# Three background steps instead of two behind each gate product, and one gate block moved from pair 1 to pair 3 of every head group

## The chip, the cores and the metric

The kernel runs on one core of one Trainium2 chip, as one launch. The metric is the device time of that launch in microseconds (us), the median of several runs. TensorE runs the matrix products, VectorE (DVE) and ScalarE (ACT) the element-wise work, GpSimd (POOL) and SyncE (SP) issue most of the transfers. Each engine works through its own list of instructions in order and waits on semaphores of the others.

## What is computed

The reference is one transformer block with attention, a convolution branch and a gated feed-forward part, followed by a second block with a gated delta rule. Only the first part of the first block matters here. For 1024 tokens of width 1024 it computes:

```python
h = rms_norm(x, g_pre_mix)
z = h @ w_in                                  # q, k, v, glu_in, z_ga, z_gc side by side
q, k, v, glu_in, z_ga, z_gc = split(z, ...)
y_attn = dilated_attention_mixer(q, k, v, rel_bias_table, w_attn_out)   # 3 head groups of 8 heads
u = glu_in[:, :1024] * sigmoid(glu_in[:, 1024:])                        # with a bias
y_conv = pointwise(silu(layer_norm(depthwise_conv_31(u))))
merged = sigmoid(z_ga) * y_attn + sigmoid(z_gc) * y_conv
```

The attention of a head works on blocks of 128 queries against one or two blocks of 128 keys: scores, a bias, a softmax, and the weighted sum of v. The three head groups differ in dilation: in group 0 seven of eight query blocks see two key blocks, in group 1 every second one, in group 2 none.

## The kernel before, in words

A planner writes out the whole program as a list of steps; then each engine's program walks that list and takes from each step the instructions that are its own. So the order of the list is the order of every engine's queue. The method `first_mix_projections` plans the part in question. It is a foreground of matrix products, with a background of small steps between them.

**Foreground.** A product of 512 columns is 24 matmuls (8 row blocks of the weight, each as high times high, high times low, low times high, since each float32 operand is split into a high and a low part). A block of 128 weight columns gives two products, h0 and h1, one for each half of the tokens. For each of the three head groups g the order is: 8 `v` products; then for each of four pairs of heads two blocks (`q`, `k`); after pairs 1 and 3 a GLU chunk (`glu_gate`, `glu_up`, each h0 and h1); and after each pair so many gate blocks as the tuple `GATES_BEHIND` says (line 2547), by the function `gates` (lines 597 to 609). A gate product is evacuated by ACT with a sigmoid into a stage tile that POOL stores. `first_plan` lists the weights in the same order.

**Weights.** Each block is fetched by SP into one of three raw tiles, copied by ACT into its high part (`whi`, line 1863) and split by DVE into its low part (`wlo`, line 2085), into one of five pairs of tiles. `prefetch` keeps four blocks ahead. In the part in question a new block is fetched once per block, after the product h0, ahead of the background steps that follow it. So in DVE's queue the split stands before those steps, and it waits for ACT's copy, which stands in ACT's queue behind the evacuation of h0.

**Background.** `pump(n)` (lines 218 to 226) gives out n steps, in turn from two streams where both have work:

- attention: one generator per pair (`attend`, from line 704). Its first step, "bias", loads the bias. Then follow eleven steps a.0 to a.10: step a.t holds the score of query block t (two products on TensorE into two banks; on DVE bias and row maximum, the negated maximum and a copy; two exponentials on ACT), the transposes of block t-2 (TensorE, then one copy on ACT) and the weighing of block t-3 (TensorE, then one copy on DVE). The weighing is the product of that transposed block with v. The last step, "store", writes the result out.
- convolution: eleven steps c.0 to c.10 per channel chunk, each of three of the 31 taps (c.10 of one), all on DVE; two chunks per head group.

If a pair's q and k tiles are still held by the pair before the last, `next_slot` (line 232) pumps until they are free: steps given out so stand in the queues with no product between. At the end of a group, `while attention: self.pump()` (line 650) gives out all that is left of the last pair, again with no product between; then the next group's `v` products begin (after group 2: the last gate block).

In each step the order within ACT's queue is the exponentials of block t, then the copy of block t-2.

Of the kernel before, what the change touches and what calls it, by code (L numbers as in the profile page):

```python
# [150 lines left out]
class Plan:  # L151
# [342 lines left out]
    def first_mix_projections(self):  # L494
# [102 lines left out]
        def gates(name, slot, j):  # L597
            block = self.weights_take(name)
            for n in range(2):
                i, tile, stage_free = stage.next()  # L600
                b, st = self.project("gate", "gate", HALF, self.column_terms(block, h, KD, slice(n * HALF, (n + 1) * HALF)),
                                     [block.ready, h_ready], act=1, tile=tile[:, :], free=stage_free, out=f"out_stage{i}",
                                     target=s["gates"][slot, j, :, n * HALF:(n + 1) * HALF])
                self.release(b, st.act_done)
                stage.free[i] = [self.count(f"out_stage{i}", 16)]
                if n:
                    self.weights_done(block, st.full)
                self.prefetch()
                self.pump(2)

        glu(0, 1)
        free = latest(fulls, x_read, ("first_act", self.counts["first_act"]), ("first_dve", self.counts["first_dve"]))
# [5 lines left out]
        for g in range(NG):  # L618
# [12 lines left out]
            for pair in range(NH // 2):  # L631
                i, (q, k), qk_free = self.next_slot(qk)
                for name, dst, scale in (("q", q, HD ** -0.5), ("k", k, 1.0)):
                    block = self.weights_take(name)
                    for n in range(2):
                        b, st = self.project("qk", "qk", HALF, self.column_terms(block, h, KD, slice(n * HALF, (n + 1) * HALF)),
                                             [block.ready, h_ready], act=1, scale=scale, free=qk_free)
                        st["dst"], st["src"] = class_order(dst, st.y, g, n)
                        self.release(b, st.act_done)
                        if n:  # L640
                            self.weights_done(block, st.full)
                        self.prefetch()
                        self.pump(2)
                qk.free[i] = None
                attention.append(self.attend(g, pair, q, k, v_sb, [st.act_done, v_ready], (qk, i)))
                if pair % 2:
                    glu(2 + 2 * g + pair // 2)
                for name, slot, j in gates_behind(g, pair):
                    gates(name, slot, j)
            while attention:  # L650
                self.pump()
            v_free = self.total(*[f"bank{b}" for b in range(8)])
        gates(*GATES[-1])
        self.setup_context()
        self.finish_background()
# [1888 lines left out]


GATES = [(name, slot, j) for j in range(KD) for slot, name in enumerate(("gate_attn", "gate_conv"))]
GATES_BEHIND = (0, 1, 1, 3)


def gates_behind(g, pair):  # L2550
    at = sum(GATES_BEHIND) * g + sum(GATES_BEHIND[:pair])
    return GATES[at:at + GATES_BEHIND[pair]]

# [135 lines left out]
```

## Time and profile before

| | |
|---|---|
| time, median of 3 runs | 4500.47 us (4500.44 to 4508.01) |
| the profiled execution's own time | 4504.68 us |
| its span, first to last instruction | 4502.9 us |
| mean granted clock of TensorE in it | 0.92 of full |
| busy: TensorE, DVE, ACT, POOL | 3906.7, 2039.4, 1238.5, 349.2 us |
| the part in question | the first 1138 us of the span |

All rows that are used are from that one profiled execution. A row of grouped instructions ends with the engine's idle time just before them and with what ended it; a row of the timeline gives start, length, engine, line, and in brackets the idle time before it. A row of a table by stretches gives start and end, length, the busy time of TensorE's matmuls, its weight loads, DVE, ACT and POOL (with the number of instructions), TensorE's granted clock (1.00 is 2.4 GHz, 0.50 would be 1.2 GHz throughout), the busy share of the DMA engines and GB/s.

### The profile page before, as it was taken

Reading aid. Unit: us, or ns where it says so; the run is one execution under the profiler, and the core shown is the slowest. Engines: PE = TensorE matmul, PEld = TensorE weight load, DVE = VectorE, ACT = ScalarE, POOL = GpSimd, SP = SyncE. Lnnn points to the kernel's source line nnn. Section 1 sums busy time; section 2 is a strip of 40 time slices with the busy share of each in tenths; the row PEclk is TensorE's granted clock in tenths of the full one; section 3 lists DMA queues with packets and bytes.
Section 4 is the critical chain, followed back from the end, with each engine's and each line's share of the span. In section 5 each row is a group of like instructions: output and inputs, shape, how many; then the busy total and the mean of one; then the engine's idle time right before and its main releaser. Section 6 shows DMA issues by size and latency. Waiting matters only on the chain.

```text
span 4502.9 us, 47572 instructions
## 1 busy us (share of the span) xinstructions
PE 3906.7 (87%) x19519; PEld 3232.7 (72%) x19519; DVE 2039.4 (45%) x3405; ACT 1238.5 (28%) x1911; POOL 349.2 (8%) x404
## 2 busy tenths in 40 slices
PE   7699998998498899999995996688987679999997
PEld 5577876877277788878784775578886468877875
DVE  5555254255454432433334544444455444444542
ACT  3133233233323322322223221212211222233321
POOL 1000000000000000000000000333332000000000
PEclk9889989899799999999997996799999789999998
DMA  4411112121254444434333212100001332234332
GB/s 109 81 56 55 48 51 62 44 59 46 90 181 138 157 126 123 139 116 130 97 103 112 75 64 79 59 20 20 20 10 41 111 107 80 85 108 122 102 94 70
DMA packets 419259, 381.45 MB, mean 85 GB/s; under 512 B 15854, under 2 KB 344291, under 8 KB 419044
## 3 DMA queue, kind: packets, MB, share of 16 engines
q1 hardware_dynamic: 395732, 301.65, 22.3%
q0 software_dynamic: 23312, 76.77, 5.7%
q8 instruction: 155, 2.54, 0.2%
q14 instruction: 60, 0.49, 0.0%
HBM read 323.63 MB, written 54.72 MB: 84 GB/s over the span
## 4 chain that ended last, share of the span: by engine, by line
PE 53%; DVE 10%; DMA 5%; ACT 3%; issue 2%; POOL 2%; POOLq 0%; SPq 0%; DVEq 0%; ACTq 0%
PE bank L1664 31%; PE bank L1745 13%; PE bank L1669 8%; DMA x<-scratch_x 2%; POOL C L1650 1%; DVE x L2257 1%; PE bank L1675 1%; DVE acc L2319 1%; DVE wlo L2085 1%; DMA x<-in_x_dram 1%; DVE bank L2254 1%; ACT whi L1863 1%; DVE T L2432 1%; DMA conv<-scratch_conv 0%; DVE A L2412 0%
## 5 line engine op out<-in xcount | busy, mean ns | idle before, releaser
L2085 DVE TENSOR_TENSOR wlo<-raw,whi 128x1024 fp32r<-128x1024 f32 (+1 forms) x421 | 504.1, 1202 | 1026.0 <-ACT whi L1863 1025.0
L1664 PE MATMUL bank<-half_hi,whi 128*128 128x512 f32 x1664 | 666.4, 401 | 30.9 <-DVE wlo L2085 16.7
L1664 PE MATMUL bank<-half_hi,wlo 128*128 128x512 f32 x1664 | 662.2, 398 | 0.0
L1664 PE MATMUL bank<-half_lo,whi 128*128 128x512 f32 x1664 | 661.3, 397 | 0.0
L1863 ACT ACTIVATE whi<-raw 128x1024 fp32r<-128x1024 f32 (+1 forms) x421 | 433.4, 1035 | 597.9 <-PE bank L1745 290.7
L1664 PE MATMUL bank<-h_hi,whi 128*128 128x512 f32 x1024 | 416.4, 407 | 3.0 <-DVE h_lo L2211 1.6
L1664 PE MATMUL bank<-h_hi,wlo 128*128 128x512 f32 x1024 | 410.0, 400 | 0.0
L1664 PE MATMUL bank<-h_lo,whi 128*128 128x512 f32 x1024 | 408.6, 399 | 0.0
L1664 PEld LDWEIGHTS bank<-half_hi,whi 128*128 128x128 f32 x1664 | 316.7, 190 | 105.4 <-DVE wlo L2085 18.1
L1664 PEld LDWEIGHTS bank<-half_lo,whi 128*128 128x128 f32 x1664 | 316.6, 190 | 73.8 <-issue 0.5
L1664 PEld LDWEIGHTS bank<-half_hi,wlo 128*128 128x128 f32 x1664 | 315.7, 190 | 71.9
L2152 DVE SCALAR_TENSOR_TENSOR conv<-u,vec,conv 128x1024 f32<-128x1024 f32 x240 | 307.9, 1283 | 6.3
L1745 PE MATMUL bank<-whi,a_hi 128*128 128x512 f32 x704 | 282.2, 401 | 12.5 <-issue 12.5
L1745 PE MATMUL bank<-whi,a_lo 128*128 128x512 f32 x704 | 279.5, 397 | 0.0
L1745 PE MATMUL bank<-wlo,a_hi 128*128 128x512 f32 x704 | 279.4, 397 | 0.0
L1664 PEld LDWEIGHTS bank<-h_hi,whi 128*128 128x128 f32 x1024 | 198.5, 194 | 47.8 <-issue 3.4
L1664 PEld LDWEIGHTS bank<-h_hi,wlo 128*128 128x128 f32 x1024 | 197.1, 193 | 44.4
L1664 PEld LDWEIGHTS bank<-h_lo,whi 128*128 128x128 f32 x1024 | 197.9, 193 | 42.0
L1745 PEld LDWEIGHTS bank<-whi,a_hi 128*128 128x128 f32 x704 | 133.1, 189 | 44.1 <-issue 13.4
L1664 PE MATMUL bank<-v,turned 128*128 128x65 f32 x560 | 102.7, 336 | 64.9 <-ACT turned L1920 64.4
L1745 PEld LDWEIGHTS bank<-wlo,a_hi 128*128 128x128 f32 x704 | 133.1, 189 | 32.3
L1745 PEld LDWEIGHTS bank<-whi,a_lo 128*128 128x128 f32 x704 | 133.2, 189 | 30.9
(359 smaller groups left out, 5863.1 us busy)
## 6 DMA issues: line engine op xcount, KB each, us to landing
raw<-in_w_in_dram SPq DMA_DIRECT2D x92, 512.0 KB, 3.9
raw<-in_w_ffn_in_dram SPq DMA_DIRECT2D x88, 512.0 KB, 5.4
raw<-in_w_up_dram SPq DMA_DIRECT2D x88, 512.0 KB, 3.8
raw<-in_w_mod_dram SPq DMA_DIRECT2D x48, 512.0 KB, 3.9
raw<-in_w_ffn_out_dram SPq DMA_DIRECT2D x44, 512.0 KB, 3.8
raw<-in_w_down_dram SPq DMA_DIRECT2D x44, 512.0 KB, 3.4
scratch_x<-x POOLq DMA_DIRECT2D x24, 512.0 KB, 3.0
x<-scratch_x SPq DMA_DIRECT2D x24, 512.0 KB, 3.8
```

Of the source, the lines that this page charges most:

```text
L1650: pool.tensor_tensor(st.m["C"][:, :, :], st.m["L"][:, :, :], st.level, ALU.mult).then_inc(sems[f"{st.sem}_pool"], 1)
L1664: done = pe.matmul(out, lhsT, rhs, start=n == 0, stop=n == len(terms) - 1)
L1669: done = pe.matmul(bank[:, h * P:(h + 1) * P], lhsT, rhs, start=True, stop=True)
L1675: done = pe.transpose(bank[:width, n * P:n * P + rows], piece, ident[:rows, :rows])
L1745: done = pe.matmul(st.banks[t][:, :], a, b, start=st.first and n == 0, stop=st.last and n == len(terms) - 1)
L1863: act.activation(st.hi, st.raw, ACT.Copy).then_inc(sems["weight_act"], 1)
L2085: dve.tensor_tensor(st.lo, st.raw, st.hi.bitcast(F32), ALU.subtract).then_inc(sems["weight_dve"], 1)
L2152: dve.scalar_tensor_tensor(st.acc, src, weight, st.acc, ALU.mult, ALU.add).then_inc(done, 1)
L2254: dve.scalar_tensor_tensor(bank[:, :], bank[:, :], inv, st.gain[:, cols], ALU.mult, ALU.mult).then_inc(done, 1)
L2257: dve.tensor_tensor(st.x[:, cols], st.x[:, cols], bank[:, :], ALU.add).then_inc(done, 1)
L2319: dve.scalar_tensor_tensor(st.acc, src, weight, st.acc, ALU.mult, ALU.add).then_inc(done, 1)
L2432: dve.tensor_tensor(x, x, st.banks[n][:, :], ALU.subtract).then_inc(done, 1)
```

## The change

```diff
@@ gates(name, slot, j), in first_mix_projections @@
                 if n:
                     self.weights_done(block, st.full)
                 self.prefetch()
-                self.pump(2)
+                self.pump(3)
@@ module level @@
-GATES_BEHIND = (0, 1, 1, 3)
+GATES_BEHIND = (0, 0, 1, 4)
```

Behind each gate product three background steps are given out instead of two. The first gate block of each group goes from behind pair 1 to behind pair 3, so pairs 2 and 3 have one and four gate blocks behind them instead of one and three. The amount of work of each kind stays the same. The steps are counted out below for group 1, from the text of both kernels; a line is a product and what stands behind it up to the next. "!" marks steps given out with no product between them and the ones before. S is a store of the convolution, U a store of the attention, B a bias load. Two stretches of each group change: A, from the end of pair 1's GLU chunk to the first q product of pair 3; and B, from the end of pair 3's GLU chunk to the first product after the group.

```
     before                                     after
A    glu_up h1  a.9 c.0                         glu_up h1  a.9 c.0 ! a.10 c.1 U
     gate h0    a.10 c.1
     gate h1    U c.2
     q h0       B c.3                           q h0       c.2 B
     q h1       a.0 c.4                         q h1       c.3 a.0
     k h0       a.1 c.5                         k h0       c.4 a.1
     k h1       a.2 c.6                         k h1       c.5 a.2
     gate h0    a.3 c.7                         gate h0    c.6 a.3 c.7
     gate h1    a.4 c.8 ! a.5 c.9 a.6 c.10      gate h1    a.4 c.8 a.5 ! c.9 a.6 c.10
                S a.7 a.8 a.9 a.10 U                       S a.7 a.8 a.9 a.10 U
B    glu_up h1  c.0 a.9                         glu_up h1  c.0 a.9
     gate h0    c.1 a.10                        gate h0    c.1 a.10 c.2
     gate h1    c.2 U                           gate h1    U c.3 B
     gate h0    c.3 B                           gate h0    c.4 a.0 c.5
     gate h1    c.4 a.0                         gate h1    a.1 c.6 a.2
     gate h0    c.5 a.1                         gate h0    c.7 a.3 c.8
     gate h1    c.6 a.2 ! c.7 a.3 c.8 a.4       gate h1    a.4 c.9 a.5
                c.9 a.5 c.10 S a.6 a.7          gate h0    c.10 S a.6 a.7
                a.8 a.9 a.10 U                  gate h1    a.8 a.9 a.10 ! U
```

Groups 0 and 2 have the same pattern, except that in A of group 0 the pair 0 is two steps further behind (a.7 where a.9 stands above).

## Rows read from the trace of the kernel before

**Rows 1.** The page: busy time of each engine.

```profile
PE 3906.7 (87%) x19519; PEld 3232.7 (72%) x19519; DVE 2039.4 (45%) x3405; ACT 1238.5 (28%) x1911; POOL 349.2 (8%) x404
```

**Rows 2.** Groups of instructions from 0 to 1138 us: weighings and transposes on TensorE.

```profile
L1664 PE MATMUL bank<-v,turned 128*128 128x65 f32 x560 | 102.7, 336 | 64.9 <-ACT turned L1920 64.4
...
L1675 PE MATMUL bank<-ident,scores 128*128 128x128 f32 x280 | 61.2, 336 | 33.1 <-ACT scores L1915 33.1
```

**Rows 3.** Stretches: uncovered attention at the end of A and B, groups 0, 1, 2.

```profile
307.80:332.70 24.90, 21.32 (x97) 18.04 (x97) 13.18 (x43) 11.29 (x20) 1.08 (x2) 0.57 0.12 43
433.80:469.80 36.00, 26.39 (x114) 20.80 (x115) 26.47 (x64) 14.33 (x26) 1.08 (x2) 0.56 0.10 34
653.40:673.90 20.50, 15.28 (x80) 12.39 (x79) 14.06 (x38) 7.46 (x16) 1.08 (x2) 0.65 0.10 39
776.50:810.80 34.30, 21.70 (x96) 16.82 (x97) 25.68 (x64) 12.94 (x26) 1.08 (x2) 0.59 0.10 36
989.10:1006.00 16.90, 10.32 (x57) 8.20 (x57) 13.66 (x38) 6.39 (x16) 1.08 (x2) 0.65 0.12 48
1101.60:1124.90 23.30, 14.51 (x74) 11.19 (x73) 19.24 (x54) 9.31 (x23) 1.08 (x2) 0.61 0.09 35
```

**Rows 4.** Stretches of two attention steps behind a product: group 0, group 2.

```profile
238.30:242.50 4.20, 4.20 (x34) 3.28 (x33) 3.06 (x14) 1.68 (x4) 0.00 (x0) 1.00 0.00 0
912.10:915.00 2.90, 2.52 (x22) 1.97 (x21) 1.70 (x13) 2.35 (x6) 0.00 (x0) 1.00 0.00 0
```

**Rows 5.** Whole stretches A and B, in turn, of groups 0, 1, 2.

```profile
253.70:332.70 79.00, 75.42 (x364) 61.12 (x363) 56.21 (x102) 29.33 (x47) 4.70 (x8) 0.87 0.21 64
397.10:469.80 72.70, 63.09 (x286) 50.24 (x285) 53.38 (x93) 25.30 (x40) 5.77 (x10) 0.78 0.21 69
603.40:673.90 70.50, 65.28 (x313) 51.90 (x311) 53.64 (x94) 26.93 (x42) 6.66 (x11) 0.90 0.23 72
740.20:810.80 70.60, 58.00 (x265) 45.86 (x264) 52.58 (x93) 23.91 (x40) 7.72 (x13) 0.80 0.22 71
940.40:1006.00 65.60, 59.02 (x283) 46.84 (x281) 52.54 (x94) 25.00 (x42) 4.70 (x8) 0.91 0.25 75
1066.20:1124.90 58.70, 49.91 (x236) 39.54 (x233) 49.75 (x92) 20.68 (x39) 5.78 (x10) 0.85 0.20 66
```

**Rows 6.** Stretches of one product: after that wait, without a wait, after a group's end.

```profile
563.60:571.00 7.40, 7.40 (x28) 5.68 (x28) 0.29 (x1) 0.01 (x1) 0.00 (x0) 0.77 0.00 1
752.90:758.40 5.50, 5.50 (x26) 4.51 (x25) 4.37 (x5) 0.60 (x1) 3.36 (x5) 1.00 0.44 144
469.80:475.60 5.80, 5.80 (x22) 5.41 (x22) 1.43 (x2) 0.00 (x0) 1.98 (x3) 0.82 0.59 142
```

**Rows 7.** Timeline of DVE, group 1: score, copy, convolution, score; last tap; split.

```profile
649.00 0.41 DVE L2163 CUSTOM_DVE_ANT_0 scores<-bank,bias 128x256 f32<-128x256 f32 x1
...
649.95 0.29 DVE L2172 COPY uo<-bank 128x130 f32<-128x130 f32 x1
650.15 3.92 DVE L2152 SCALAR_TENSOR_TENSOR conv<-u,vec,conv 128x1024 f32<-128x1024 f32 x3
654.02 0.29 DVE L2163 CUSTOM_DVE_ANT_0 scores<-bank,bias 128x128 f32<-128x128 f32 x1
...
665.01 1.28 DVE L2152 SCALAR_TENSOR_TENSOR conv<-u,vec,conv 128x1024 f32<-128x1024 f32 x1
...
773.40 1.23 DVE L2085 TENSOR_TENSOR wlo<-raw,whi 128x1024 fp32r<-128x1024 f32 x1 [3.55 <-ACT whi L1863]
```

**Rows 8.** Timeline of ACT in B of group 1: between two gate products.

```profile
769.82 0.69 ACT L1915 ACTIVATE scores<-scores,astat 128x128 f32<-128x128 f32 x2 [3.86 <-DVE astat L2166]
770.53 1.28 ACT L1899 ACT_TABLE_LOAD   x1
771.82 0.60 ACT L1899 ACTIVATE stage<-bank 128x512 f32<-128x512 f32 x1
```

**Rows 9.** Timeline of PE, group 1: a weighing after two steps behind one product.

```profile
562.70 1.11 PE L1664 MATMUL bank<-v,turned 128*128 128x65 f32 x8 [3.18 <-ACT turned L1920]
```

## The prediction

> **What bounds the kernel now.** I read the page first: TensorE is busy 87% of the span and DVE 45% [rows 1], so anything that only moves work about must win or lose in TensorE's waits. The groups by line come next. In the first 1138 us TensorE waits 64.9 us before the weighings, nearly all for ACT's copy of the transposes, and 33.1 us before the transposes, for the exponentials [rows 2]. Almost all else in that part is products back to back. The third view is a table by stretches: where attention is given out without a product to cover it, TensorE is at 0.56 to 0.65 of its clock [rows 3]. The three stretches at the ends of the groups last 36.0, 34.3 and 23.3 us, the three inside the groups 24.9, 20.5 and 16.9 us. The same steps cost little behind products. Behind a product two steps with two key blocks take 4.2 us of TensorE, two with one block 2.9 us, 0.4 us of it a wait [rows 4]; added up by block sizes, a.2 to a.10 need some 15.4, 12.9 and 9.8 us. The ends of the groups thus waste about 20.6, 21.4 and 13.5 us, 55 us together, and that is what the change can reach.
>
> The fourth view shows what it may run into. In the stretches A and B DVE alone is busy 50 to 56 us of 59 to 79 [rows 5]. Both convolution chunks of a group are worked off there. In A of group 1 DVE idles 17 us of 70.5; take 11.2 us of product away and that is gone but for the waits that it can't avoid. So I read A and B by DVE's queue.
>
> **Part 1, steps without cost.** The sum of products, steps, splits and transfers doesn't change. Removing a gate block takes two products of 5.5 us [rows 6] and their turn-over, 11.2 us, out of A, and puts the same into B. The three gate stores and the bias load that POOL passes come in the same order and well ahead of their users: in B of group 1 the bias is issued about 757 us and used at 766 us at the earliest. SP's fetches stay four blocks ahead. I cost these at nothing; a late bias would add its lateness once per pair to DVE's queue.
>
> **Part 2, stretch A loses its cover.** Durations on DVE, start to start: a score with two key blocks 0.95 us (with one, by its instructions, 0.70 us), a copy of a weighing 0.20 us, a convolution step 3.85 us, a split 1.15 us, the overlap of 0.08 us with what follows taken off [rows 7]. In group 1 the last tap of A starts at 665.0 and ends at 666.2 us [rows 7]. After the change DVE's queue from the first split of A (613.2 us: two weighings, q h0, its evacuation and ACT's copy after 603.4 us) is: three splits 3.5, eight full convolution steps 30.8, the last tap 1.2, seven scores 5.7, four copies 0.8. To this come two waits for ACT, since a split follows a score: DVE's score ends, then ACT runs two exponentials, a copy, a table load, the gate's sigmoid and the high part before DVE may split. The row shows 3.55 us of DVE idle for that chain [rows 7, 8]; with the copy of block t-2 I take 3.85 us, and 2.6 us behind a k product, whose evacuation needs no table. Sum 48.4 us, so the last tap ends at 661.6 us, 4.6 us earlier than before, and what follows it is the same as before. TensorE has given up 11.2 us of cover and the end moves by only 4.6. The same sum gives 4.5 us in group 0 and 4.0 us in group 2. A becomes shorter by 13 us in the three groups, where 33.6 us of products left it: **20.5 us are lost**.
>
> **Part 3, stretch B gains cover.** Group 1, walked from 740.2 us. Up to product h1 of the first gate nothing changes. Then DVE has c.1 to c.3, a split and c.4 ahead of score 0, which ends at 766.8, with its exponentials at 767.5; TensorE asks for transpose 0 at 765.5 and waits 2 us. Scores 1 and 2 end at 771.6 and 776.2. The copy of block 0 stands behind the exponentials of block 2, so weighing 0 starts at 777.3 instead of 774.9. DVE idles 3.85 us to the split at 780.0. Weighing 1 waits for exponential 3 (to 787.5, 1.7 us), weighing 2 for exponential 4 behind c.8 (to 791.8, 2.1 us). After such a wait the clock falls: a wait of 3.18 us before a weighing is followed by a product at 0.77 of the clock that takes 7.40 us for 5.50 [rows 6, 9], 1.6 us more than with the usual turn-over. So product h0 of the last gate ends at 799.5. Its split, the last tap and score 6 come behind it, weighing 4 starts at 805.2 (2.8 us waited), product h1 ends at 812.9, and three steps follow without a product between, with 3.7 us. The next v product starts at 816.5 us instead of 810.8: B grows by 5.7 us while a block of 11.2 us came into it, a gain of 5.5 us. By the same walk weighings 2 and 4 start at 450.4 and 465.1 us in group 0 and B ends at 477.5, 7.7 us later than before; in group 2, whose last gate has no split behind h0, at 1116.3 and 1127.1, with the end at 1136.2, 11.3 us later. The first product of the next stage then starts warm: before, the first 5.8 us of group 1's v products ran at 0.82 of the clock [rows 6], which is 1.0 us lost, and 1.1 and 1.2 us by the same reading in the others. B together: 24.7 minus 3.3, **21.4 us longer**, for 33.6 us of products taken in.
>
> **A rule weighed.** Every set in B now holds both a sigmoid and exponentials, so I count ten table loads in B of group 1 where there are five: 15 more in the kernel. The row shows a load of 1.28 us and the sigmoid's start 1.31 us after the exponentials' end, so nothing but the load lies between [rows 8]. Loads go out as soon as ACT is free, and only those in the chain of part 2 are on the path; they are in the 3.55 us. The Trainium skill, "ScalarE: Activation LUTs", section "What ACT_TABLE_LOAD costs", puts a switch at 1283 ns for the load and some 1380 ns of drain. The trace agrees on the load and shows no drain. By the rule, as an estimate, the sum would be 15 times 1.38 us, up to 20.7 us, worse.
>
> **The sum.** -13.0 in A and +21.4 in B: +8.4 us. The profiled execution of 4504.7 us would take 4513 us; the median lies 4.2 us under that execution, so 4509 us. For this kernel a measurement can tell about 0.2%, 9 us, from no change: the forecast is "no change, a little on the slow side".
>
> **Bounds.** Not in the trace before is a product after waits of 1.7 to 2.1 us in two steps close to each other. It costs between nothing and 1.9 us, the difference of the two product rows [rows 6]. The walk has two such products per group that reach the end, so 0 to 11 us in all; I took 1.6 each, nearest to the row. The second unknown is the 3.85 us wait of DVE: two per B, one or two per A. If it were nothing because ACT's high part comes ahead, A and B would each end some 4 to 6 us earlier per group, 24 us together.
>
> **Rivals.**
>
> *It works as meant (faster).* DVE's lag is made up behind the products, and TensorE's own work sets the end. Then B takes in 11.2 us and gives back the waste of the ends, 55 us and 3.3 us of cold starts; new waits remain where a set holds two or three steps. The nearest rows are three such sets per group with 3.2 us, 3 us and 1 us and two cold products, 10.4 us per group [rows 6, 9]. A loses the cover of a.10 alone (1 us in groups 1 and 2, 4 us in group 0). Sum: -58 + 31 + 6 = -21 us, 4479 us. For it: the ends' waste is real [rows 3]. Against: DVE's 50 to 54 us in B [rows 5] and the splits that wait for ACT [rows 7]. It decides if DVE reaches score 4 of B before TensorE reaches its transpose.
>
> *The clock stays down (slower).* The mechanism is in B and at the end of A: TensorE waits about 2 us in each of four to five successive sets, and if the granted clock then doesn't come back between them, each product there runs like the 7.40 us row. In the walk three products per B are counted as warm that stand between such waits, and one per A: four products with 1.6 us in three groups, 19 us, of which those that DVE covers anyway (about half) cost nothing. Forecast plus 10 us: 4519 us. It decides when waits of 2 us and less are followed by products at a clock under 0.9. For it: the uncovered stretches stay at 0.56 to 0.65 although TensorE is busy most of them [rows 3]. Against: after a wait of 3.18 us half of the next product is at full clock again [rows 6, 9].
>
> *ACT is slower than its rows* (the rule above, on the path): up to 4529 us. Nothing in the rows speaks for it.
>
> **How the numbers follow.** Forecast 0.50, with its own range 4500 to 4516; the faster rival 0.22; the slower one 0.26; the rule 0.02. The forecast lies at the upper edge of "within 0.2%" (4491.5 to 4509.5), so I put a bit more than two thirds of its chance inside and the rest above. Faster than by 0.2%: 0.19, nearly all of the first rival. Slower: 0.26 + 0.02 + 0.12 = 0.40. Within: 0.41. The range goes down to 4486, the bound without DVE's waits before the splits (4509 minus 24), which leaves out the better part of the faster rival (about 0.13), and up to 4524, past the slower rival by half of its own charge, which leaves out about 0.07.
>
> **What the profile after would show.** Right: TensorE without a stretch at the ends of the groups, the last weighings directly ahead of the next v products; B of 80, 76 and 70 us and A of 74.5, 66 and 61.6 us; waits of 1.5 to 3 us before weighings 1, 2 and 4 of each B, ended by ACT's copy; DVE idle 3 to 5 us before the splits in B, ended by ACT's high part; about 15 more table loads. Wrong: if A shortens by 9 us or more per group, DVE wasn't the pace there; if weighing 2 of B doesn't wait, the walk of part 3 has DVE too late; if the products between waits show 5.5 us each, the clock isn't charged; and if the new ends still hold uncovered steps, the count of steps is wrong.

## The result, and the profile after

The changed kernel takes 4515.99 us (median; 4510.60 to 4520.88) where the kernel before takes 4501.74 us in the same session (4500.44 to 4508.01): a ratio of 1.0029, 95% interval 1.0016 to 1.0042. A second session of the same pair gave 1.0024 (1.0015 to 1.0033). So it is 10 to 14 us slower, just past the 0.2% that a measurement can tell from no change. The forecast was +8.4 us. Its profiled execution took 4520.52 us, near the upper end of its runs, with a span of 4518.7 us and a mean granted clock of 0.92, as before. The page's busy rows [rows 1] are now:

```profile
PE 3913.5 (87%) x19519; PEld 3235.7 (72%) x19519; DVE 2038.0 (45%) x3405; ACT 1255.9 (28%) x1925; POOL 349.1 (8%) x404
```

The work is the same but for 14 more instructions on ACT, all table loads. The table by stretches, A and B in turn of groups 0, 1 and 2, has the columns of [rows 5]:

```profile
258.40:331.00 72.60, 64.83 (x314) 52.13 (x315) 54.81 (x101) 24.71 (x42) 3.63 (x6) 0.86 0.18 55
395.60:475.10 79.50, 68.98 (x335) 54.86 (x333) 54.31 (x94) 33.64 (x48) 6.85 (x12) 0.91 0.24 77
609.30:675.20 65.90, 57.56 (x265) 44.94 (x263) 52.29 (x93) 24.59 (x39) 5.59 (x9) 0.82 0.20 61
742.70:819.00 76.30, 65.43 (x313) 51.75 (x311) 53.53 (x94) 32.48 (x48) 8.81 (x15) 0.91 0.25 80
949.00:1010.60 61.60, 49.46 (x234) 38.56 (x233) 51.24 (x93) 22.68 (x39) 3.57 (x6) 0.86 0.20 63
1072.20:1141.20 69.00, 60.18 (x283) 47.67 (x281) 50.82 (x93) 28.09 (x46) 6.85 (x12) 0.90 0.20 64
```

Against [rows 5], A is shorter by 6.4, 4.6 and 3.9 us (worked out at hundredths of a us, 14.9 together, for 33.6 us of products taken out) and B longer by 6.8, 5.7 and 10.3 us (22.8 together, for 33.6 us taken in). The first product after each group starts warm (behind group 0 at a granted clock of 1.00 where it was 0.82) and the three together are 2.8 us shorter. That makes +5.1 us. The profiled spans differ by 15.8 us; the rest lies outside A and B and is taken up below.

The groups of instructions from 0 to 1154 us, which answer to [rows 2]:

```profile
L1664 PE MATMUL bank<-v,turned 128*128 128x65 f32 x560 | 94.1, 314 | 74.7 <-ACT turned L1920 74.2
L1675 PE MATMUL bank<-ident,scores 128*128 128x128 f32 x280 | 56.0, 312 | 34.6 <-ACT scores L1915 34.6
L1915 ACT ACT_TABLE_LOAD x33 | 42.3, 1283 | 0.6
L1899 ACT ACT_TABLE_LOAD x21 | 26.9, 1283 | 0.4
```

The steps themselves got cheaper: the weighings' busy time fell from 102.7 to 94.1 us and that of the transposes from 61.2 to 56.0, and the granted clock of B, 0.78, 0.80 and 0.85 before, is 0.91, 0.91 and 0.90, since the steps now stand between products. But TensorE waits 74.7 us before the weighings where it waited 64.9. The end of the group is covered, and the wait has moved in between the products. The timeline of TensorE in B of group 1 shows where:

```profile
770.10 0.44 PE L1675 MATMUL bank<-ident,scores 128*128 128x128 f32 x2 [2.18 <-ACT scores L1915]
...
779.67 0.66 PE L1664 MATMUL bank<-v,turned 128*128 128x65 f32 x4 [0.82 <-ACT turned L1920]
...
789.94 1.10 PE L1664 MATMUL bank<-v,turned 128*128 128x65 f32 x8 [3.26 <-ACT turned L1920]
...
794.23 1.12 PE L1664 MATMUL bank<-v,turned 128*128 128x65 f32 x4 [1.46 <-ACT turned L1920]
...
808.06 0.68 PE L1664 MATMUL bank<-v,turned 128*128 128x65 f32 x4 [2.85 <-ACT turned L1920]
```

ACT is named as the releaser, but it isn't the late one. DVE's timeline in the same stretch, its splits (with a first one at 743.37 us that doesn't wait):

```profile
750.66 1.22 DVE L2085 TENSOR_TENSOR wlo<-raw,whi 128x1024 fp32r<-128x1024 f32 x1 [2.51 <-ACT whi L1863]
763.63 1.22 DVE L2085 TENSOR_TENSOR wlo<-raw,whi 128x1024 fp32r<-128x1024 f32 x1
782.51 1.23 DVE L2085 TENSOR_TENSOR wlo<-raw,whi 128x1024 fp32r<-128x1024 f32 x1 [3.81 <-ACT whi L1863]
803.97 1.23 DVE L2085 TENSOR_TENSOR wlo<-raw,whi 128x1024 fp32r<-128x1024 f32 x1 [5.54 <-ACT whi L1863]
```

And ACT's, ahead of the last of these splits:

```profile
798.21 0.91 ACT L1915 ACTIVATE scores<-scores,astat 128x256 f32<-128x256 f32 x2 [4.03 <-DVE astat L2166]
799.02 0.57 ACT L1920 ACTIVATE turned<-bank 128x512 f32<-128x512 f32 x1
799.61 1.28 ACT L1899 ACT_TABLE_LOAD   x1
802.39 0.60 ACT L1899 ACTIVATE stage<-bank 128x512 f32<-128x512 f32 x1 [1.50 <-PE bank L1664]
802.89 1.05 ACT L1863 ACTIVATE whi<-raw 128x1024 fp32r<-128x1024 f32 x1
```

The chain goes round in a ring: ACT's exponentials wait 4.03 us for DVE's score, DVE then stands still for 5.54 us with convolution and the next scores behind the split, the split waits for ACT's high part, that one stands behind the gate's sigmoid, the sigmoid waits for TensorE's product, and TensorE's next weighing waits 2.85 us for the exponentials that DVE let come late.

### The profile page after: what moved, and what is told of

Read it like the earlier page. It is cut to its first block, busy times and chain, and to the rows that moved or that the text cites. A ratio compares the mean times of both kernels' runs of the same rounds, so it can differ in the third digit from the quotient of the medians.

```text
span 4518.7 us, 47600 instructions
## 1 busy us (share of the span) xinstructions
PE 3913.5 (87%) x19519; PEld 3235.7 (72%) x19519; DVE 2038.0 (45%) x3405; ACT 1255.9 (28%) x1925; POOL 349.1 (8%) x404
## 4 chain that ended last, share of the span: by engine, by line
PE 68%; DVE 16%; DMA 6%; ACT 4%; issue 3%; POOL 2%; POOLq 0%; SPq 0%; DVEq 0%; ACTq 0%
PE bank L1664 45%; PE bank L1745 12%; PE bank L1669 8%; DVE conv L2152 4%; DMA x<-scratch_x 2%; DVE wlo L2085 1%; PE bank L1675 1%; POOL C L1650 1%; ACT whi L1863 1%; DMA raw<-in_w_in_dram 1%; DVE x L2257 1%; DVE acc L2319 1%; DMA x<-in_x_dram 1%; DVE scores L2163 1%; DVE bank L2254 1%
## 5 line engine op out<-in xcount | busy, mean ns | idle before, releaser
L1664 PE MATMUL bank<-h_hi,whi 128*128 128x512 f32 x1024 | 427.5, 417 | 3.0 <-DVE h_lo L2211 1.6
L1664 PE MATMUL bank<-v,turned 128*128 128x65 f32 x560 | 94.1, 314 | 74.7 <-ACT turned L1920 74.2
```

The source lines that it names most:

```text
L1664: done = pe.matmul(out, lhsT, rhs, start=n == 0, stop=n == len(terms) - 1)
```

## The experiments

Three theories stood at the start, and a fourth came up after the first late split. **Theory 1**: DVE's queue, convolution steps and splits that wait for ACT in one row, sets the pace of A and B; dense steps then only move the wait. **Theory 2**: TensorE's clock, which falls after each wait, eats the gain. **Theory 3**: the added table loads lie on the path. **Theory 4**: a split that stands ahead of the steps costs the same wherever it stands, so moving it is worth the same in both kernels. All ratios below are to the kernel before in the same session; lengths of A and B are read from the one profiled execution of each kernel, between the same products. What lies behind the part in question is the same work in all of them, and yet takes 3364 to 3383 us in these executions, so the lengths say more about the change than the whole times do.

| kernel | time, us | ratio (95%) | A, groups 0, 1, 2 | B, groups 0, 1, 2 |
|---|---|---|---|---|
| before | 4501.7 to 4506.4 | 1 | 79.0, 70.5, 65.6 | 72.7, 70.6, 58.7 |
| changed, first session | 4515.99 | 1.0029 (1.0016 to 1.0042) | 72.6, 65.9, 61.7 | 79.5, 76.3, 69.0 |
| changed, second session | 4516.92 | 1.0024 (1.0015 to 1.0033) | 72.9, 65.9, 61.7 | 81.0, 76.5, 68.9 |
| three steps alone | 4495.75 | 0.9974 (0.9963 to 0.9984) | 79.6, 66.9, 64.2 | 70.3, 68.0, 56.7 |
| gate block alone | 4509.37 | 1.0009 (1.0001 to 1.0018) | 73.2, 65.9, 61.7 | 76.5, 75.7, 63.4 |
| changed, gates' splits late | 4466.21 | 0.9919 (0.9906 to 0.9931) | 64.5, 62.0, 57.7 | 66.1, 65.0, 66.5 |
| three steps, gates' splits late | 4468.16 | 0.9922 (0.9909 to 0.9935) | 68.7, 68.3, 62.9 | 63.1, 59.4, 55.2 |
| before, gates' splits late | 4492.87 | 0.9975 (0.9965 to 0.9984) | 74.4, 70.5, 65.5 | 68.5, 66.4, 58.4 |
| before, a third of the taps | 4434.16 | 0.9847 (0.9833 to 0.9861) | 67.4, 65.6, 60.5 | 63.0, 57.9, 51.0 |
| changed, a third of the taps | 4410.83 | 0.9792 (0.9780 to 0.9805) | 58.4, 53.8, 49.7 | 68.6, 65.6, 59.1 |
| changed, chunk deferred | 4509.75 | 1.0008 (0.9999 to 1.0018) | 73.3, 65.9, 61.7 | 76.8, 74.1, 68.9 |
| changed, splits late, chunk deferred | 4487.95 | 0.9965 (0.9952 to 0.9978) | 64.6, 62.0, 57.7 | 70.8, 71.4, 63.4 |
| changed, all splits late | 4439.49 | 0.9852 (0.9835 to 0.9868) | 64.5, 61.1, 56.9 | 66.3, 66.6, 62.4 |
| before, all splits late | 4467.60 | 0.9922 (0.9908 to 0.9935) | 75.9, 70.5, 65.5 | 68.6, 66.4, 58.3 |

### The two halves of the change, and the change again

Three steps alone, and then the gate block alone:

```diff
@@ gates @@
-                self.pump(2)
+                self.pump(3)
```

```diff
@@ module level @@
-GATES_BEHIND = (0, 1, 1, 3)
+GATES_BEHIND = (0, 0, 1, 4)
```

> Only the first half of the change: three background steps behind each gate product, gate blocks where they were before (0, 1, 1, 3). Theory 1 (DVE's in-order queue of convolution, splits and scores paces A and B): A keeps its cover and moves little (-1 us per group). In B the extra steps are given out behind the three gates, and what is left over, c.10 and a.6 to a.10, takes about 13 us; B of about 69, 65 and 60 us against 72.7, 70.6 and 58.7 before. Sum about -11 us, 4490 us. Theory 2 (the density itself costs: waits in sets of two steps cool TensorE's clock): slower than before, 4505 to 4512 us, with products between the waits at 7 us and more.

> Only the second half: the gate block of pair 1 goes behind pair 3, two steps behind each gate product as before. Theory 1: A falls as in the full change (by about 5 us per group, DVE's queue holds it), B grows by some 3 to 4 us per group since the uncovered end shortens from a.2 to a.5; sum about -3 us, 4498 us, no change that can be told. So the two halves would not add up: -11 and -3 alone, +14 together. Theory 2 (density costs): the moved block alone takes uncovered steps away and gains 10 us or more, 4490 us or less.

> The changed kernel itself once more, beside the others on the same chip: 4511 to 4520 us. The profiled execution was already 3.6 us late at the first v product, ahead of anything that the change touches; if that is chance, this profile begins like the one of before, and A and B have the same lengths as in the first profile (72.6, 65.9, 61.7 and 79.5, 76.3, 69.0 us).

Three steps behind a gate product, without the move, are a gain: 0.26%, 10.7 us. The gate block alone comes out level: 2.9 us slower by medians, 0.09%, where 3 us faster was expected and neither can be told from no change. A gives 14.3 us back and B takes 13.6. The two don't add up: -10.7 and +2.9 make -8, and together they are +10.5 in that session. On top of three steps, the moved block takes only 10.5 us off A (79.6, 66.9, 64.2 to 72.6, 65.9, 61.7, of 33.6 us of products taken out) and puts 29.8 us into B (70.3, 68.0, 56.7 to 79.5, 76.3, 69.0). So the moved block does the damage, once the steps are dense. The rows of group 1 for three steps alone, A and B:

```profile
603.00:670.00 67.00, 63.56 (x314) 50.71 (x312) 53.70 (x94) 26.95 (x42) 6.67 (x11) 0.94 0.24 75
736.20:804.20 68.00, 58.26 (x265) 46.23 (x263) 52.51 (x93) 26.47 (x42) 7.73 (x13) 0.81 0.23 74
```

In that A TensorE is busy 63.56 of 67.0 us at 0.94, while the changed kernel's A has two products less, 57.56 us busy, and lasts only 1.1 us less. That is what a stretch looks like whose pace another engine sets.

### The split moved behind the steps

```diff
@@ gates @@
-                self.prefetch()
-                self.pump(3)
+                self.pump(3)
+                self.prefetch()
```

The fetch, ACT's high part and DVE's split of the next block come behind the background steps of each gate product instead of ahead of them. The same edit was made to the kernel before (with `pump(2)`) and to three steps alone.

> The full change, but in the gate products the next weight block is fetched behind the three background steps instead of ahead of them, so the split stands last in DVE's queue of that set and ACT's high part behind its exponentials. Theory 1: DVE's waits for ACT ahead of splits (3.8 and 5.5 us in B of group 1, 3.9 us in A) go; the chains behind them end 8 us earlier per B and 4 us per A, 25 to 35 us together: 4480 to 4491 us, faster than before. Theory 2 (clock) and a theory 3 (the 14 additional table loads, 18 us of ACT, are what costs) both expect 4510 to 4516 us, as the number of loads and of steps per set stays.

> The kernel before with one edit: behind gate products the next weight block is fetched after the two background steps, not ahead of them. Theory 1 (DVE's queue, and its waits for ACT ahead of splits, pace A and B, the more so the denser the steps): before has three such waits of 2.5 to 3.6 us per B and two of about 2 us per A, and some of them lie in slack; gain 12 to 24 us, 4482 to 4494 us, so clearly less than the 51 us that the same edit gave the changed kernel. Then with splits last the change itself would be worth 15 us or more. Theory 4 (the place of the split is worth the same in any kernel, some 45 us, and the change costs 10 us in either): 4455 to 4462 us.

> Three steps behind each gate product, gate blocks where they were before, split behind the steps. Theory 1: the half that gained (11 us) and the split that no longer waits add up, A keeps its cover; the moved gate block bought nothing in B where three steps are given out, so this is as fast as the full change with late splits or faster, 4455 to 4468 us. Theory 4: 4450 us.

In the changed kernel it is worth 50.7 us, more than expected, and the result beats the kernel before by 0.8%. In the kernel before it is worth 12.7 us, so theory 4 falls. The changed kernel with late splits has the same 14 extra table loads (x33 and x21 in its groups), the same steps and the same stores as without; that takes theory 3 away as the cause. A and B of group 1, then all splits in that B:

```profile
582.20:644.30 62.10, 54.54 (x266) 43.01 (x264) 52.20 (x93) 24.59 (x39) 5.60 (x9) 0.87 0.21 65
712.00:777.00 65.00, 61.07 (x313) 48.85 (x311) 53.71 (x94) 32.45 (x48) 8.80 (x15) 0.97 0.29 94
```

```profile
712.74 1.22 DVE L2085 TENSOR_TENSOR wlo<-raw,whi 128x1024 fp32r<-128x1024 f32 x1
...
725.31 1.22 DVE L2085 TENSOR_TENSOR wlo<-raw,whi 128x1024 fp32r<-128x1024 f32 x1
...
739.79 1.22 DVE L2085 TENSOR_TENSOR wlo<-raw,whi 128x1024 fp32r<-128x1024 f32 x1
...
755.22 1.22 DVE L2085 TENSOR_TENSOR wlo<-raw,whi 128x1024 fp32r<-128x1024 f32 x1
...
770.23 1.23 DVE L2085 TENSOR_TENSOR wlo<-raw,whi 128x1024 fp32r<-128x1024 f32 x1 [1.52 <-ACT whi L1863]
```

DVE has the same 53.7 us of work and waits for ACT once, for 1.5 us, after the last tap. The 11.9 us of idle time before the splits (2.51, 3.81 and 5.54) are gone but for this, and B is 11.3 us shorter. By the profiled executions 43.2 of the 50.7 us lie in A and B (45.1 against the second session's profile). The edit moves SP's fetch and ACT's copy along with the split, so one might credit those. But in no A or B of the changed kernel does ACT's copy wait as much as 0.2 us, for a transfer or anything else, and ACT's exponentials in B of group 1 wait for DVE, up to 5.5 us, not for the end of the copy; DVE's waits before the splits are all for that copy. Three steps alone with late splits come out the same as the full change with late splits (4468.2 and 4466.2 us), so the place of the gate block no longer matters: what harm it did went with the split ahead of DVE's ready work.

### A light convolution

```diff
@@ convolve @@
-            taps = range(lo, min(lo + 3, TAPS))
+            taps = range(lo, lo + 1)
```

Of the three taps of a convolution step two are left out, in the kernel before and in the changed one; all waits, loads and steps stay.

> The kernel before with one tap in each convolution step instead of three (two thirds of the taps left out): DVE's convolution step takes 1.28 instead of 3.85 us, nothing else changes. It is the base of the next one. Theory 1: the uncovered ends shorten by 5 to 12 us per stretch: about 4445 us.

> The changed kernel with the same two thirds of the taps left out. Theory 1 (DVE's load): with 28 us less of DVE work per stretch the change no longer costs 10 to 14 us; against the base with light convolution it is level or faster, -15 to +3 us. Theory 2 or 3 (clock or table loads, which stay): 8 us or more slower than its base, as with the full convolution.

Here the change is a gain of 23.3 us by medians, more than the 15 us at most that were expected. Of the 26 us between the two profiled executions only some 14 lie where the change acts: A is 31.6 us shorter, B 21.4 longer, the first products 4.1 shorter. The other 13 lie behind the part in question, where the edits change nothing, so the nearness to the 21 us of the rival "works as meant" is at least in part luck. What the light taps alter is A, which gives back 31.6 of 33.6 us where it gave 14.9. B still grows about as much (21.4 for 22.8), since B of the kernel before becomes shorter by as much with light taps. A and B of group 1 of the changed kernel with light taps, and its splits in B that wait:

```profile
551.40:605.20 53.80, 50.08 (x265) 39.64 (x263) 27.17 (x73) 24.73 (x39) 5.59 (x9) 0.98 0.23 74
673.10:738.80 65.70, 62.00 (x314) 49.71 (x312) 28.38 (x74) 32.47 (x48) 8.80 (x15) 0.95 0.28 93
```

```profile
681.14 1.23 DVE L2085 TENSOR_TENSOR wlo<-raw,whi 128x1024 fp32r<-128x1024 f32 x1 [5.16 <-ACT whi L1863]
...
693.03 1.23 DVE L2085 TENSOR_TENSOR wlo<-raw,whi 128x1024 fp32r<-128x1024 f32 x1 [6.76 <-ACT whi L1863]
...
705.90 1.23 DVE L2085 TENSOR_TENSOR wlo<-raw,whi 128x1024 fp32r<-128x1024 f32 x1 [4.62 <-ACT whi L1863]
...
722.70 1.22 DVE L2085 TENSOR_TENSOR wlo<-raw,whi 128x1024 fp32r<-128x1024 f32 x1 [6.84 <-ACT whi L1863]
```

The waits of TensorE in B of group 1 (total, times, the longest one), of the changed kernel, then of the changed kernel with light taps, then with the gates' splits late:

```profile
PE bank L1664 <- ACT turned L1920: 8.7, 5, 3.3
PE bank L1675 <- ACT scores L1915: 2.2, 1, 2.2
```

```profile
PE bank L1664 <- ACT turned L1920: 3.7, 3, 2.9
```

```profile
PE bank L1664 <- ACT turned L1920: 3.8, 3, 3.1
```

With light taps DVE waits 23.4 us before these four splits, twice as long as in the changed kernel, and yet TensorE waits 3.7 us in that B instead of 10.9. The 2.9 us that are left stand behind the last split. So the waits of the splits cost little by themselves; they cost when DVE has a backlog. Together the two experiments show theory 1 in both its parts: take DVE's work away, or take its waits away, and the change is a gain, of some 14 us in the one and 25 us in the other by A, B and the first products (23 and 27 us by medians). Table loads and steps are the same in both, and the clock rises with the waits gone (0.95 and 0.97 in B of group 1, where it was 0.91): theory 3 falls, and theory 2 is a consequence, not the cause.

### A convolution chunk put off to the next group

```diff
-                        convolution.append(self.convolve(j, i, up, acc, st.dve_done))
+                        (later if j >= 2 and j < 2 * NG and j % 2 else convolution).append(...)
...
         for g in range(NG):
             blocks = [self.weights_take("v") for _ in range(4)]
+            convolution += later
+            later.clear()
```

> The changed kernel, with the convolution chunk that pair 3's GLU brings in groups 0 and 1 given out behind the next group's v products instead of in stretch B; group 2 is unchanged. Theory 1 (DVE's queue with the convolution steps in it sets B's pace): B of groups 0 and 1, 79.5 and 76.3 us in the changed kernel, falls by 8 to 12 us each, toward the 68.6 and 65.6 us that B had with a light convolution; B of group 2 stays within 1 us of 69.0; the whole kernel comes 12 to 25 us under the changed kernel, 4492 to 4504 us where the kernel before has 4504. Theory 2 (clock) and theory 3 (table loads on the path): waits between ACT and TensorE are the same in number, and three attention steps instead of two now stand behind each product, so B of groups 0 and 1 stays at 76 us or more and the kernel within 8 us of 4516.

> The changed kernel with the gates' fetch and split behind the background steps, and with the convolution chunk of pair 3's GLU of groups 0 and 1 given out behind the next group's v products. Theory 1: the late split has taken most of DVE's queue off the path in B already (66.1 and 65.0 us in groups 0 and 1), so the deferral adds less than in the changed kernel, 0 to 8 us; the kernel at 4458 to 4467 us. If the convolution itself and not the splits were what is left on the path, B of groups 0 and 1 would fall by another 5 us or more each and the kernel to 4456 us or less.

B of groups 0 and 1 fell by 2.7 and 2.2 us where theory 1 gave 8 to 12 (that of group 2, without the edit, by 0.1), and the whole kernel by 6.2 us against the changed kernel's median, where 12 to 25 stood. With late splits it became some 21 us slower, not 0 to 8 faster. Both expectations missed; for the first, what theories 2 and 3 gave came true in the time (within 8 us of 4516) and in B of group 0 (76 us or more), not in B of group 1. The edit does more than it says: `pump` takes in turn from two streams, and with one of them empty three attention steps of one pair follow each other. The timeline of TensorE in B of group 1 (changed kernel, chunk deferred; its lines are two further down):

```profile
755.39 0.44 PE L1677 MATMUL bank<-ident,scores 128*128 128x128 f32 x2 [2.98 <-ACT scores L1917]
...
759.52 1.12 PE L1677 MATMUL bank<-ident,scores 128*128 128x128 f32 x4 [2.53 <-ACT scores L1917]
...
773.73 0.66 PE L1666 MATMUL bank<-v,turned 128*128 128x65 f32 x4 [1.65 <-ACT turned L1922]
...
786.96 1.11 PE L1666 MATMUL bank<-v,turned 128*128 128x65 f32 x8 [1.55 <-ACT turned L1922]
```

Step a.3 transposes the block whose exponentials step a.1 asked for just before, so each pair of steps waits for its own chain, 8.7 us in all, and the last three products of B have nothing behind them. This can't tell theory 1 from its rivals. It shows that the convolution steps also space the attention steps out.

### All splits late

```diff
@@ glu, gates, and the q and k products: each time @@
-                    self.prefetch()
-                    self.pump(2)
+                    self.pump(2)
+                    self.prefetch()
```

In the gates of the changed kernel it is `pump(3)`, in the kernel before `pump(2)`.

> The changed kernel with the fetch and split of the next weight block placed behind the background steps everywhere: gate, GLU, q and k products. Theory 1: the remaining splits that stand ahead of convolution and attention steps in DVE's queue wait for ACT's high part behind each q, k and GLU product too, though these have no table load in their chain; A, which has q and k products of pair 2 inside it, falls by another 2 to 5 us per group from 64.5, 62.0 and 57.7 us; the kernel comes 5 to 25 us under the version with the gates' splits late alone, 4445 to 4465 us. Rival: the place of the split matters behind gate products alone, since only there the sigmoid's table load stands between the exponentials and the high part: A and B stay within 1.5 us, the kernel at 4462 to 4474 us. A second rival, slower: a split placed late comes too late for its own product, and TensorE waits before it; then waits ended by DVE's low part appear before q and k products and the kernel is over 4474 us.

> The kernel before with the fetch and split of the next weight block placed behind the background steps of every gate, GLU, q and k product; two steps behind a gate product and (0, 1, 1, 3) as before. With the changed kernel this edit gave 4439.5 us. If the change is worth what it was worth with the gates' splits late alone (4492.9 without it, 4466.2 with it, 27 us), this kernel comes at 4462 to 4470 us, and its stretches outside A and B are shorter than in the kernel before by about as much as in the changed kernel (k products of pair 1 in group 0 9 us, the products of pair 3 some 3 to 5 us per group), while the ends of the groups keep their uncovered steps. Rival: with every split late, DVE is off the path also where attention is given out two by two, and the change has nothing left to gain: 4445 us or less.

This is the fastest kernel of the study: 4439.5 us, 1.5% under the kernel before. It is also below the 4445 to 4465 us that were expected, and for another reason: the time was expected from A, 2 to 5 us per group, and A gained 0, 0.9 and 0.8 us. It came from stretches that the argument had left alone: the product k h1 of pair 1 in group 0 starts 28.0 us after k h0, where it was 37.4, and the way from the first q product of pair 3 to the last of its GLU chunk is 5.1, 3.0 and 4.9 us shorter than with the gates' splits late alone. In group 0 TensorE waits there for the first transpose that it needs, once:

```profile
215.01 0.69 PE L1675 MATMUL bank<-ident,scores 128*128 128x128 f32 x2 [28.44 <-ACT scores L1915]
```

```profile
207.60 0.69 PE L1675 MATMUL bank<-ident,scores 128*128 128x128 f32 x2 [20.76 <-ACT scores L1915]
```

The first row is of the kernel before, the second of the changed kernel with all splits late. DVE's backlog sets this way too: with light taps, and the splits where they were, k h1 starts 13.9 us after k h0 in both kernels. The same edit without the change gives 4467.6 us, so the change is worth 28 us by medians there, as expected. The late split also has a price, which the second rival named: before the first v product TensorE now waits 9.0 us for a split, where it waited 1.2 us:

```profile
99.57 0.79 PE L1664 MATMUL bank<-whi,h_hi 128*128 128x512 f32 x1 [9.02 <-DVE wlo L2085]
```

Leaving the split ahead of the steps in the first GLU chunk alone might bring most of these 8 us back, as an estimate from the two waits; that wasn't run.

## Why the prediction was right where it was

**What bounds it.** That A and B are paced by DVE's queue was the step on which the forecast stood, against "works as meant", and the late splits show it for A and B of the changed kernel, the light convolution above all for A.

**Part 1.** Holds. In no A or B of the changed kernel's profile does TensorE, DVE or ACT wait 0.2 us or more for a store, a fetch or a bias.

**Part 2.** 74.5, 66 and 61.6 us forecast, 72.6, 65.9 and 61.7 measured. Group 0 was 1.9 us too long, the others within 0.1. -13.0 stood for -14.9. The two waits of DVE priced at 2.6 and 3.85 us show as 2.52 and 3.82 us in A of group 1.

**Part 3.** 80, 76 and 70 us forecast, 79.5, 76.3 and 69.0 measured: +24.7 stood for +22.8. Taken from the end of the GLU chunk (2.4 us later than before), the walk of group 1 holds nearly to the instruction: weighing 0 at 777.2 (forecast 777.3), the split at 780.1 (780.0), weighing 2 at 791.8 (791.8), product h0 of the last gate to its end at 799.9 (799.5), weighing 4 at 805.6 (805.2), the next v product at 816.6 (816.5). Weighing 1 starts when it was forecast too (787.5), but TensorE waits 3.26 us for it where 1.7 stood, and 1.46 us for weighing 2 where 2.1 stood. The warm start after the groups was worth 2.8 us for the 3.3 forecast.

**The cold products.** Two per B were charged, three came. Stretches of one product each, behind waits of 2.18, 0.82, 1.46 (just after one of 3.26) and 2.85 us:

```profile
770.30:777.60 7.30, 7.30 (x28) 5.57 (x26) 7.12 (x12) 3.83 (x5) 0.55 (x1) 0.77 0.09 36
780.10:785.90 5.80, 5.80 (x29) 4.52 (x27) 3.36 (x3) 3.65 (x4) 0.54 (x1) 1.00 0.25 86
795.10:802.40 7.30, 7.30 (x28) 5.63 (x28) 3.26 (x9) 2.68 (x5) 0.00 (x0) 0.78 0.01 2
808.50:815.90 7.40, 7.40 (x28) 5.93 (x28) 0.29 (x1) 2.37 (x4) 0.00 (x0) 0.77 0.15 61
```

The first one, behind the transpose, wasn't charged: it runs at 0.77 behind 2.18 us, and the slower rival, which decides from waits of 2 us and less, was near to being right there. It didn't move the end, since DVE's split (782.51 us in its row, 780.1 on the scale above) came when it was forecast: DVE's queue covered it.

**A rule weighed.** 15 more loads were counted, 14 came. No drain shows here either: in B of group 1 two exponentials end at 770.04, the load runs from 770.06 to 771.34 and the sigmoid starts at 771.36 us. The Trainium skill, "ScalarE: Activation LUTs", section "What ACT_TABLE_LOAD costs", has some 1380 ns of drain per switch, which these rows don't agree with. The version with late splits keeps all 14 loads and is 51 us faster.

**The sum.** A, B and the first products came to +5.1 us in the profiled execution, where 8.4 stood: 3.3 us too much. What the sum lacked is the time outside A and B. In the profiled execution the stretches between them grew by 5.4 us, the first 254 us, which the change doesn't touch, by 4.7 us, and all that comes behind the part by 0.6. In the second session's profiled execution (13.6 us longer than that of before) the first 254 us were as before; A, B and the first products gave +7.0, the stretches between them about 3, and 3.7 us lay behind the part. So the forecast put nothing where 10.7 and 6.6 us came, and that its total is as near as it is to the measured 10 to 14 us is in part luck: the mechanism in A and B is shown, the rest isn't explained by it. The stretches between A and B of groups 1 and 2, in the kernel before and then in the changed one:

```profile
673.90:740.20 66.30, 60.72 (x284) 47.73 (x284) 12.96 (x59) 21.71 (x36) 3.94 (x6) 0.93 0.12 37
...
1006.00:1066.20 60.20, 55.88 (x266) 44.11 (x266) 11.71 (x59) 20.46 (x36) 1.94 (x3) 0.96 0.12 34
```

```profile
675.20:742.70 67.50, 61.92 (x284) 48.88 (x284) 12.96 (x60) 21.72 (x36) 3.94 (x6) 0.90 0.12 36
...
1010.60:1072.20 61.60, 57.27 (x266) 45.29 (x266) 11.70 (x59) 20.45 (x36) 1.94 (x3) 0.92 0.14 38
```

The instructions and the waits are the same (5.58 us each time in group 1, 4.32 and 4.33 in group 2, length less TensorE's busy time), and TensorE's busy time is 1.2 and 1.4 us longer at a granted clock of 0.90 and 0.92 instead of 0.93 and 0.96. Why the clock is lower there stays open. In the second session's execution the same stretch of group 1 was 60.6 us from first q to last GLU product as before (60.7), and that of group 2 1.6 us longer, so part of it is chance.

**The bounds.** DVE's wait before a split was put at 3.85 us twice per B. The rows show 3.81 and 5.54 us, with 2.51 us before an earlier one: the last split waits for product h0 itself, which the prices hadn't in them, though the walk put that product's end right. The bound "nothing, if the high part comes ahead" was worked out as 24 us; late splits took 50.7 us off. Of these 43.2 us lie in A and B by the profiled executions, so the bound was too small there as well. The likely reason, not measured apart, is that the waits also hold up the steps behind them, which makes weighings wait, and cold products follow: in B of group 1 TensorE's waits fall from 10.9 to 3.8 us and its clock rises from 0.91 to 0.97.

**Still open.** The rest of the kernel, behind the part in question, takes 3364 to 3383 us in the profiled executions of this study without an edit in it (3371.9 and 3375.0 in the two of the changed kernel). Of the some 21 us that the deferral loses with late splits, 14 lie there by the profiled executions, and so do 13 of the 26 us of the light pair and some 8 to 11 of what the late splits gain. Nothing here says why; differences of that size between single executions show nothing about the edit.

## What to carry to other kernels

Cover is worth what the slowest queue in the stretch leaves of it: before giving out steps more densely, add up the other engines' work in that stretch with the waits in their rows, since a product moved off a stretch that DVE paces (33.6 us out, 14.9 back) buys little there. An instruction that waits for another engine belongs behind the ready work of its queue, not ahead of it, if its result isn't needed soon: that order (fetch, copy and split moved together) was worth 12.7 us in the kernel before and 50.7 us once the steps were dense. And an edit that seems neutral or bad may be good behind a second one: the same change is +10 to +14 us, -27 us with the gates' splits late, and -28 us with all of them late.

## What the runs showed of the hardware

A product behind a wait of 0.82 us ran at a granted clock of 1.00 in 5.80 us; behind waits of 2.18 and 2.85 us it ran at 0.77, the 7.30 and 7.40 us of a product part of which is at the lower of the two levels (its matmuls start 0.43 us apart there and 0.23 us apart later). And the same instructions with the same waits ran at 0.96 in one execution and 0.92 in the other, 1.4 us apart in 60.
